# Two interleaved streams per direction in the RWKV-7 stage, and a larger stagger between S5 groups

**Profiler page.** One profiled execution on the slowest core, in us unless ns is written; L12 is line 12 of the kernel. 1 busy time (PEld: TensorE's weight loads), 2 busy tenths in 40 slices (PEclk: granted clock), 3 DMA queues, 4 the chain that ended last, 5 costly groups with the idle time before them and its releaser, 6 DMA issues.

```text
span 9486.2 us, 100737 instructions; the slowest of 8 cores (9417.6 to 9486.2 us)
## 1 busy us (share of the span) xinstructions
PE 3671.7 (39%) x24840; PEld 2083.5 (22%) x24840; DVE 4776.9 (50%) x10040; ACT 2304.3 (24%) x4482; POOL 3252.8 (34%) x4864
## 2 busy tenths in 40 slices
PE   4122223355443434266441122242654433442663
PEld 3111111232222222133131111111322222221221
DVE  1499943534455555411323999625344555554113
ACT  1111134212333333111112111242123333331111
POOL 0099941001233333232300799510012333332333
PEclk7555556566655555577655555565666555555786
DMA  3100000000000000011221000000000000000122
GB/s 87 23 1 1 1 12 1 1 19 11 1 1 1 1 1 1 14 15 17 72 95 34 1 1 1 12 1 1 19 11 1 1 1 1 1 1 14 16 31 71
DMA packets 111674, 140.55 MB, mean 15 GB/s; under 512 B 69248, under 2 KB 81152, under 8 KB 109824
## 3 DMA queue, kind: packets, MB, share of 16 engines
q0 software_dynamic: 81056, 44.70, 3.6%
q1 hardware_dynamic: 20928, 65.28, 2.1%
q10 hardware_dynamic: 9120, 24.12, 0.8%
HBM read 160.96 MB, written 17.83 MB: 19 GB/s over the span
## 4 chain that ended last, share of the span: by engine, by line
PE 29%; DVE 26%; issue 17%; ACT 12%; DMA 8%; POOL 6%; DVEq 1%; ACTq 0%; SPq 0%; POOLq 0%
PE rwbank L355 9%; PE mgpg L355 6%; DVE s5xa L364 4%; ACT L361 3%; DMA mgwg<-w_in 3%; DVE rw_U L364 2%; PE hgbk L355 2%; DVE hgS L374 1%; PE s5py L355 1%; DVE s5cw L598 1%; DVE rw_TB L1248 1%; PE mgpb L355 1%; PE rwpp L355 1%; PE pm L355 1%; PE s5pb L355 1%
## 5 line engine op out<-in xcount | busy, mean ns | idle before, releaser
L355 PE MATMUL mgpg<-uT,mgwg 128*128 128x512 bf16 (+1 forms) x2304 | 591.7, 407 | 367.7 <-DMA mgwg<-w_in 367.7
L355 PE MATMUL s5py<-s5hb,ctb 128*128 128x128 bf16 x1152 | 208.8, 289 | 1281.2 <-DVE s5xa L364 1086.0
L598 DVE TENSOR_TENSOR_SCAN s5cw<-s5ones,s5st,s5xa 128x128 f32<-128x128 f32 x1152 | 618.7, 604 | 0.0
L379 ACT CAST s5hb<-s5xa 128x256 bf16<-128x256 f32 x576 | 231.5, 404 | 1521.9 <-POOL s5xa L364 1488.9
L364 DVE TENSOR_TENSOR s5xa<-s5xa,s5xb 128x128 f32<-128x128 f32 x1152 | 591.9, 581 | 0.0
L361 ACT ACT_TABLE_LOAD x330 | 423.4, 1283 | 671.6 <-PE rwbank L355 139.6
L364 POOL TENSOR_TENSOR s5xa<-s5cw,s5PT 128x256 f32<-128x256 f32 x576 | 435.5, 784 | 374.0 <-DVE s5cw L598 374.0
L364 POOL TENSOR_TENSOR rw_ALT<-rw_A1T,maskb 128x512 bf16<-128x512 bf16 x432 | 488.8, 1152 | 201.9 <-PE rwbank L355 169.1
L364 POOL TENSOR_TENSOR s5xa<-s5xa,s5xb 128x128 f32<-128x128 f32 x1152 | 544.7, 505 | 0.0
L364 POOL TENSOR_TENSOR s5xb<-s5cw,s5PT 128x256 f32<-128x256 f32 x576 | 405.8, 733 | 0.0
L355 PEld LDWEIGHTS mgpg<-uT,mgwg 128*128 128x128 bf16 x2304 | 244.6, 107 | 667.3 <-issue 537.5
(11 more groups left out here) (323 smaller groups left out, 10577.4 us busy)
## 6 DMA issues: line engine op xcount, KB each, us to landing
mgwg<-w_in POOLq DMA_DIRECT2D x64, 256.0 KB, 4.1
adw<-ada_w SPq DMA_DIRECT2D x6, 2048.0 KB, 11.8
adw<-ada_w ACTq DMA_DIRECT2D x6, 2048.0 KB, 10.9
mghin<-hin SPq DMA_DIRECT2D x18, 512.0 KB, 4.3
h<-mgot SPq DMA_DIRECT2D x18, 512.0 KB, 2.9
mghin<-h SPq DMA_DIRECT2D x16, 512.0 KB, 3.9
out<-mgot SPq DMA_DIRECT2D x16, 512.0 KB, 2.9
xin<-hin SPq DMA_DIRECT2D x9, 512.0 KB, 3.6
```

The costliest lines, as they stand in the source:

```text
L355: S.op('pe', lambda e: e.matmul(out, lhsT=lhsT, rhs=rhs, start=start, stop=stop), reads=r, writes=w)
L379: S.op('act', lambda e: e.copy(out=out, in_=in_), reads=r, writes=w)
L598: S.op('dve', lambda e, u=u, ri=ri, q=q: e.tensor_tensor_scan(out=u['C'][:, ri, :], data0=ones[:], data1=u['A'][:, ri, :], initial=sst[:, ...
```

**Timings so far.**

| | us |
|---|---|
| median time of the kernel | 9415.75 |
| the profiled execution, its own time | 9487.66 |
| span in the profile, slowest core (core 7) | 9486.2 |
| VectorE busy | 4776.9 (50%) |
| TensorE matmuls busy | 3671.7 (39%) |
| GpSimd busy | 3252.8 (34%) |
| ScalarE busy | 2304.3 (24%) |
| S5, 500 to 1180 us: VectorE, GpSimd busy of 680 | 680.00, 631.25 |
| RWKV-7 steps, 2450 to 3860 us: TensorE, VectorE busy of 1410 | 566.75, 741.21 |

**Task.**

```python
def s5_mixer(u, lam_re, lam_im, log_dt, b_re, b_im, c_re, c_im, d_skip, h0):
    ...
    bu = jnp.einsum('dgnp,dbtgp->dbtgn', b_bar, ug)
    bu = bu.at[:, :, 0].add(a_bar[:, None] * h0)
    a_seq = jnp.broadcast_to(a_bar[:, None, None], bu.shape)
    _, h = lax.associative_scan(_linear_combine, (a_seq, bu), axis=2)
    c_mat = lax.complex(c_re.astype(f32), c_im.astype(f32))
    y = jnp.einsum('gpn,btgn->btgp', c_mat, from_dirs(h)).real.reshape(bsz, t_len, D_BRANCH)
    return y + d_skip.astype(f32) * u.astype(f32), h[:, :, -1]

def _rwkv7_step(s, inp):
    r, w, k, v, kk, a = inp
    sa = jnp.einsum('dbhvk,dbhk->dbhv', s, -kk)
    s = s * w[..., None, :] + sa[..., None] * (kk * a)[..., None, :] + v[..., None] * k[..., None, :]
    return s, jnp.einsum('dbhvk,dbhk->dbhv', s, r)
```

**Modification.** In the S5 stage the interval between the starts of groups goes from 8 rounds to 11. In the RWKV-7 stage the preparation stays one piece for each direction, and what follows it is split into two generators, one for each pair of heads (`j`), with buffers and state keys of their own. `unit` advances one of its two streams at each turn, so four streams take turns. The number of matmuls stays; evacuations and elementwise operations cover half as many columns and are twice as many, except the per-pair state update, which was already separate. The subtractions for `Tm` and `TTm` now read two halves of one PSUM bank, and there are more `yield`s, so that the consumers of a bank are emitted a turn after its matmuls. Left out below are declarations of the same kind and bookkeeping of keys.

```diff
@@ -632,7 +632,7 @@
                         tt('dve', yacc[:, j, n0:n0 + L], yacc[:, j, n0:n0 + L], pyr, ALU.add, [pyk, 'yacc'], ['yacc'])
 
                     glist = [(step, d, j) for step in range(NTL) for d in range(2) for j in range(2)]
-                    run_pipelined((s5group(gi, *g) for gi, g in enumerate(glist)), 8)
+                    run_pipelined((s5group(gi, *g) for gi, g in enumerate(glist)), 11)
                     S.barrier()
                 for j in range(2):
                     stt(yacc[:, j, :], ub[:, j, :], pv('s5d', j), yacc[:, j, :], ALU.mult, ALU.add, ['s5u', 'yacc', 'pvt'],
...
-                        BUF[d_]['A2T'] = B("A2T_%d" % d_, [128, 4, 128])
-                        BUF[d_]['A3T'] = B("A3T_%d" % d_, [128, 4, 128])
-                        BUF[d_]['A4T'] = B("A4T_%d" % d_, [128, 4, 128])
-                        BUF[d_]['ALT'] = B("ALT_%d" % d_, [128, 4, 128])
-                        BUF[d_]['Tm'] = B("Tm_%d" % d_, [128, 4, 128])
-                        BUF[d_]['TTm'] = B("TTm_%d" % d_, [128, 4, 128])
-                        BUF[d_]['Xb'] = B("Xb_%d" % d_, [128, 4, 128])
-                        BUF[d_]['RHS'] = B("RHS_%d" % d_, [128, 4, 128])
-                        BUF[d_]['BYb'] = B("BYb_%d" % d_, [128, 4, 128])
-                        BUF[d_]['NY'] = B("NY_%d" % d_, [128, 4, 64])
-                        BUF[d_]['RH'] = B("RH_%d" % d_, [128, 2, 128])
-                        BUF[d_]['GTb'] = B("GTb_%d" % d_, [128, 2, 2, 128])
-                        BUF[d_]['ZLG'] = B("ZLG_%d" % d_, [128, 2, 2, 64], F32)
-                        BUF[d_]['Z0b'] = B("Z0b_%d" % d_, [128, 2, 2, 64])
+                        for j_ in range(2):
+                            sfx = "_%d_%d" % (d_, j_)
+                            SB = dict()
+                            SB['TM'] = B("TM" + sfx, [128, 3, 128])
+                            for nm_ in ('A1T', 'A2T', 'A3T', 'A4T', 'ALT', 'Tm', 'TTm', 'Xb', 'RHS', 'BYb'):
+                                SB[nm_] = B(nm_ + sfx, [128, 2, 128])
+                            SB['NY'] = B("NY" + sfx, [128, 2, 64])
+                            SB['RH'] = B("RH" + sfx, [128, 128])
+                            SB['GTb'] = B("GTb" + sfx, [128, 2, 128])
+                            SB['ZLG'] = B("ZLG" + sfx, [128, 2, 64], F32)
+                            SB['Z0b'] = B("Z0b" + sfx, [128, 2, 64])
+                            BUF[d_][j_] = SB
                         BUF[d_]['GLt'] = B("GLt_%d" % d_, [128, 2, 2], F32)
                     banks = [ps(st2, "rwbank%d" % i, [128, 512], F32) for i in range(8)]
                     bcnt = [0]
...
                         KKN, KKNk = BUF[d]['KKN']
                         KT, KTk = BUF[d]['KT']
                         RTb, RTk = BUF[d]['RT']
-                        TM, TMk = BUF[d]['TM']
...
@@ -1272,145 +1253,162 @@
                             tt('pool', Y[:, 3, :, tsl], Y[:, 3, :, tsl], TA[:], ALU.add, ['Y3', TAk], ['Y3'])
                         if stop == 'rw_u3':
                             return
+                        subs = [stream(d, j, t, rev, tsl, KT, KTk, RTb, RTk, GLt, GLk) for j in range(2)]
+                        while subs:
+                            for g in list(subs):
+                                try:
+                                    next(g)
+                                except StopIteration:
+                                    subs.remove(g)
+                                yield
+
+                    def stream(d, j, t, rev, tsl, KT, KTk, RTb, RTk, GLt, GLk):
...
+                        Z0b, Z0k = SB['Z0b']
+                        Z, _zk = Zst[d]
+                        Zk = 'rw_Zs_%d_%d' % (d, j)
                         ptb, ptbk = bank()
                         ptv = ptb[:].bitcast(BF16).rearrange("p (a b) -> p a b", a=8)
                         for x in range(3):
-                            for j in range(2):
-                                tr(ptv[:, x * 2 + j, :], KT[:, x, j, :], identb, [KTk, 'cstb'], [ptbk])
-                        cp('act', TM[:].rearrange("p a b -> p (a b)"), ptv[:, 0:6, :].rearrange("p a b -> p (a b)"), [ptbk], [TMk])
-                        if stop == 'rw_u4':
-                            return
-                        yield
-                        def amat(dst, dstk, li, ri_src, ri_k, mslot, use_act=False):
+                            tr(ptv[:, x, :], KT[:, x, j, :], identb, [KTk, 'cstb'], [ptbk])
+                        yield
+                        cp('act', TM[:], ptv[:, 0:3, :], [ptbk], [TMk])
+                        yield
+
+                        def amat(dst, dstk, li, ri_src, ri_k, mslot):
+                            pas = []
                             for par in range(2):
                                 hp = par * 64
                                 pa, pak = bank()
-                                pav = pa[:, 0:256].rearrange("p (j t) -> p j t", j=2)
-                                for j in range(2):
-                                    rhs = (RTb[hp:hp + 64, j, :] if ri_src is None else KT[hp:hp + 64, ri_src, j, :])
-                                    mm(pav[:, j, :], KT[hp:hp + 64, li, j, :], rhs, [KTk, ri_k], [pak])
+                                rhs = (RTb[hp:hp + 64, j, :] if ri_src is None else KT[hp:hp + 64, ri_src, j, :])
+                                mm(pa[:, 0:128], KT[hp:hp + 64, li, j, :], rhs, [KTk, ri_k], [pak])
+                                pas.append((pa, pak))
+                            return pas
+
+                        def aevac(pas, dst, dstk, mslot):
+                            for par, (pa, pak) in enumerate(pas):
                                 if mslot is None:
-                                    cp('act', dst[:, par::2, :], pav, [pak], [dstk])
+                                    cp('act', dst[:, par, :], pa[:, 0:128], [pak], [dstk])
                                 else:
-                                    tt('dve', dst[:, par::2, :], pav, maskb[:, mslot, :].unsqueeze(1).broadcast_to([128, 2, 128]), ALU.mult,
-                                       [pak, 'maskb'], [dstk])
-                        amat(A1T, A1k, 1, 0, KTk, None)
-                        amat(A2T, A2k, 2, 0, KTk, 2 + d)
-                        amat(A3T, A3k, 1, None, RTk, 4 + d)
-                        amat(A4T, A4k, 2, None, RTk, 4 + d)
-                        if stop == 'rw_u5':
-                            return
-                        yield
-                        idb4 = identb.unsqueeze(1).broadcast_to([128, 4, 128])
-                        cp('pool', Tm[:], idb4, ['cstb'], [Tmk])
-                        cp('pool', TTm[:], idb4, ['cstb'], [TTk])
+                                    tt('dve', dst[:, par, :], pa[:, 0:128], maskb[:, mslot, :], ALU.mult, [pak, 'maskb'], [dstk])
+                        for (dst, dstk, li, rs, rk, ms) in ((A1T, A1k, 1, 0, KTk, None), (A2T, A2k, 2, 0, KTk, 2 + d),
+                                                            (A3T, A3k, 1, None, RTk, 4 + d), (A4T, A4k, 2, None, RTk, 4 + d)):
+                            pas = amat(dst, dstk, li, rs, rk, ms)
+                            yield
+                            aevac(pas, dst, dstk, ms)
+                            yield
+                        idb2 = identb.unsqueeze(1).broadcast_to([128, 2, 128])
+                        cp('pool', Tm[:], idb2, ['cstb'], [Tmk])
+                        cp('pool', TTm[:], idb2, ['cstb'], [TTk])
                         for lv in range(6):
-                            tt('pool', ALT[:], A1T[:], maskb[:, 6 + d * 6 + lv, :].unsqueeze(1).broadcast_to([128, 4, 128]), ALU.mult,
+                            tt('pool', ALT[:], A1T[:], maskb[:, 6 + d * 6 + lv, :].unsqueeze(1).broadcast_to([128, 2, 128]), ALU.mult,
                                [A1k, 'maskb'], [ALk])
                             yield
                             px, pxk = bank()
-                            pxv = px[:].rearrange("p (h t) -> p h t", h=4)
-                            for h in range(4):
-                                mm(pxv[:, h, :], ALT[:, h, :], Tm[:, h, :], [ALk, Tmk], [pxk])
+                            pxv = px[:, 0:256].rearrange("p (h t) -> p h t", h=2)
+                            for par in range(2):
+                                mm(pxv[:, par, :], ALT[:, par, :], Tm[:, par, :], [ALk, Tmk], [pxk])
                             yield
                             cp('act', Xb[:], pxv, [pxk], [Xbk])
                             yield
                             py_, pyk = bank()
-                            pyv = py_[:].rearrange("p (h t) -> p h t", h=4)
-                            for h in range(4):
-                                mm(pyv[:, h, :], Xb[:, h, :], TTm[:, h, :], [Xbk, TTk], [pyk])
+                            pyv = py_[:].rearrange("p (x h t) -> p x h t", x=2, h=2)
+                            for par in range(2):
```

(158 more changed lines are left out.)

12 lines of the change are left out of this document (4 added, 8 removed).

**Estimate beforehand.** The prediction took S5 groups to be bound by the yacc add waiting for the previous group's GpSimd, ScalarE and TensorE chain. 9416 + 300 (S5) - 54 (RWKV) = 9662 us; it predicted 9660 us, range 9560 to 9780.

**Effect.** The edit cost 2.8% of the run time.

The changed kernel takes 9681.78 us (median of 11 runs, 9671.54 to 9755.48), beside 9430.82 us for the kernel before in its runs of the same comparison. The ratio is 1.028, with a 95% interval of 1.0247 to 1.0314 (the quotient of the two medians is 1.0266, inside it): the change makes the kernel slower, by 2.8%. The predicted 9660 us is 22 us short of it, and the range of 9560 to 9780 us holds it.

A forecast was written before the change was run, and what follows sets the result against it.

The forecast's parts named there:

- The S5 term: S5 stage: the add waits ahead of the next group's scans; period 11.12 to 13.2 us, 144 groups, plus 300 us.
- the theory: S5, interval 12: period is add, VectorE work before GpSimd's start, plus 10.66 us chain; 14.8 to 15.1 us a group.
- The RWKV-7 term: RWKV stage: levels save 3 us, the last 18 us lose 1.5; net 1.5 us for 36 steps, minus 54 us.
- the levels: RWKV step, six levels: four streams hide more latency; 3.0 us a level against about 3.6, 3 us saved.
- the last 18 us of a step: RWKV step: 28 VectorE operations become nearly twice as many while the streams' state updates overlap; 1.5 us lost.
- the preparation: RWKV step: its first 38.7 us, preparing both directions, stay as they are.
- The rival that the prediction feared most: RWKV stage: shorter levels, masks and tail save 9 us a step, 324 us, giving about 9390 us; no separate chance stated.

**Why the prediction was right in its sum and wrong in one of its two terms.**

**The cause of the measured 2.8%.** With 11 rounds between S5 groups instead of 8, each group's last VectorE operation, the add of its projected output into `yacc`, is emitted ahead of the next group's scans. VectorE works in order, so those scans wait until GpSimd, ScalarE and TensorE have finished the group before; VectorE's idle time before the add is 1.95 us in each group, where it had none. A group takes 13.00 us instead of 11.12, and the two S5 stages together 269 us more. With the interval alone raised to 11, and the RWKV-7 stage left as before, the kernel took 1.0282 times its former time (1.0242 to 1.0321); the whole change measured 1.028. With the interval at 11 but the add emitted one group later, in the same place before scans but with its input long ready, the ratio was 1.001 (0.9985 to 1.0034) and the period 11.12 us. So the loss is this wait, and neither the wider interval itself nor the interruption of VectorE.

The Trainium skill, in "Perfetto Trace Analysis" (section "Tensor Engine Instruction (MATMUL, LD_WEIGHTS)"), says that VectorE, ScalarE and GpSimd are "strict FIFO". The traces agree: VectorE stood idle for 1.95 us with eight scans queued behind the add, though these scans wait for nothing else: with the add emitted a group later they started with no idle time before them.

**The S5 term: the mechanism held, the size was about 11% too large.** The prediction read, in the kernel before, 13.16 us from the scans to the last matmul of a group, took a period of 13.2 and forecast plus 300 us. The period measured 13.00 us and the term plus 269. The chain itself took 12.68 us (704.08 to 716.76), 0.48 less: GpSimd, now idle when the scans started, began 2.13 us after them instead of 2.49, which is 0.36 of it. The add and the gaps around it take the other 0.32 us of the period. With an interval of 12 the add moved ahead of four VectorE operations more and the period grew to 13.61 us, in one run of 9818.78 us. The order was as the theory had it, but I had expected 14.8 us or more, because I priced these four beside a working GpSimd.

**The RWKV-7 term: minus 54 us was wrong; it is zero, as far as can be measured.** With the four streams alone the ratio was 1.0004 (0.9983 to 1.0024), so between 16 us less and 23 us more. The prediction added up what the parts of a step would save or lose, and this is the step that failed:

- It took the levels at 3.6 us each before and 3.0 after, 3 us saved over the six. It was 0.8. The larger part of this error is the 3.6, which only the first levels take. The prediction's own row has 17 us for the levels, 2.8 each, and in the trace the first five take 3.33 us on average (2950.44 to 2967.09), a late one 3.11 (from the Tm subtraction at 2961.28 to that at 2964.39). The rest is the 3.0. The operation was priced nearly right (0.37 us estimated, 0.33 us apart in the trace), but in each level VectorE is also idle for 0.43 us before a matmul's result comes, so a level takes 3.17 us.
- Masks: they had no term at all, and no reason was given. 12 operations of 128x256 became 24 of 128x128 and this part grew by 1.9 us.
- It put 1.5 us lost in the last 18 us of a step. 1.5 us were lost at GTb and ZLG and 0.25 at the output, but the overlapped Z updates gave back 2.5, so this part gained 0.75.
- It left the preparation as it was. The preparation became 1.1 us shorter. Somewhat under half of this comes from ScalarE's copy of the transposed keys, which no longer stands ahead of the second direction's preparation: with only that copy moved, the gap between the two preparations fell from 3.73 to 3.21 us and the RWKV-7 stage took 14 us less in the trace, too little for the measured time to show (ratio 0.998, 0.9942 to 1.0017). The cause of the rest is open.

**Where the gain of the streams went.** With masks, GTb and ZLG cut in halves and no streams, the kernel was 1.0194 times as long (1.0142 to 1.0245), some 180 us. The changed kernel issues the same halves and comes out level, so its streams win back what the halves cost it, in the Z updates above all. That cost is somewhat smaller there. In VectorE's rows of one step the masks take 7.25 us instead of 5.26 and GTb with ZLG 6.12 instead of 3.61 (without streams 7.22), 4.5 us together; in the windows of the step, where shorter waits are set against it, 1.9 plus 1.5 us are left, 122 us over 36 steps. How much of the win is hidden latency in each part was not tested one by one.

**What was luck in the sum.** The forecast of 9660 us is 22 us from the measured 9681.78. Its S5 term was 31 us too high and its RWKV-7 term 54 us too low, so the two errors cancel in part, and the kernel before ran 15 us slower in the runs of the comparison (9430.82 us) than in the two that the sum started from (9416).

**The rival that the prediction feared most** was that the streams save 9 us a step and so pay for the S5 stall. The window that gained most saved 2.5 us, the whole step 0.7, and the whole stage nothing.

**What to carry to other kernels.**

In a software pipeline that is emitted round by round, write down for every in-order engine where the last, waiting operation of one stage lands among the next stage's operations: here one small add in front of eight scans cost 1.88 us of every 13, and moving it alone gave all of that back, as far as can be measured. More rounds between starts means fewer groups in flight, and costs once a consumer lands ahead of work that could have run. Before splitting a unit into more streams, count the operations of the engine that is fullest in each part, and price a half by its size: half of a 128x512 subtraction took 0.33 us instead of 0.61, half of a 128x256 mask 0.30 instead of 0.43, and half of a 64x128 operation hardly less than the whole. Splitting operations of the last two kinds can eat all the latency which the streams hide.

**What the runs showed of the hardware.**

- Beside a working GpSimd, VectorE's additions and subtractions of two SBUF tiles took 2.5 to 2.8 times as long. With an interval of 12 rounds between S5 groups, four of 128x128 f32 took 0.89 us with GpSimd idle and 2.50 us with GpSimd at work. VectorE's timeline of the first two groups in the kernel before shows it again. GpSimd has nothing to do until 463.55, and the first eight take 1.70 us; in the next group, beside GpSimd, eight take 4.34. The products that read one input from PSUM take about 1.40 us for four in either case:

```profile
457.14 1.42 DVE L364 TENSOR_TENSOR s5xa<-s5pb,s5QT 128x256 f32<-128x256 f32 x4 [1.26 <-PE s5pb L355]
458.48 1.41 DVE L364 TENSOR_TENSOR s5xb<-s5pb,s5QT 128x256 f32<-128x256 f32 x4
459.80 1.70 DVE L364 TENSOR_TENSOR s5xa<-s5xa,s5xb 128x128 f32<-128x128 f32 x8
...
465.29 1.39 DVE L364 TENSOR_TENSOR s5xa<-s5pb,s5QT 128x256 f32<-128x256 f32 x4
...
467.92 4.34 DVE L364 TENSOR_TENSOR s5xa<-s5xa,s5xb 128x128 f32<-128x128 f32 x8
```

  The Trainium skill, in "SBUF — State Buffer" (section "SBUF: two separate sides"), says that GpSimd and a VectorE operation with two SBUF inputs contend for a shared pair of ports; the trace agrees in that the additions and subtractions, with two inputs in SBUF, grow and the products, with one, do not.
- A faster TensorE clock bought the changed kernel little in the levels. In the windows of one step the granted clock was 0.96 of full speed after and 0.66 before, and TensorE's matmuls took 11.16 us instead of 13.98, yet the levels went only from 17.99 to 17.22 us, with VectorE busy 15.10 us of them. Without streams the levels became shorter by more: with masks, GTb and ZLG halved, the granted clock from the first `Tm` subtraction of a step to its first `RH` was 0.85, and this stretch took 18.79 us, against 20.20 us at 0.67 before, with VectorE busy 14.12 and 14.15 us of it. That the clock alone did this was not tested. Over the whole kernel the mean granted clock of a core was 0.598 to 0.608 in the twelve runs with the streams alone, against 0.583 to 0.599 in the 23 runs of the kernel before beside them, and the time was the same.
- A VectorE operation this small hardly gets cheaper when it is halved: without streams, four GTb subtractions of 64x64 take 1.18 to 1.19 us, 0.30 each, and two of 64x128 take 0.66 us, 0.33 each.
